# A hybrid SSD, pooling and expert kernel: TensorE makes a group's first z projection between the transpositions of its latent and its context tiles

## The edit

The wait for the context SiLUs stays where it was. Ahead of it, behind the fourth latent tile, TensorE now makes the group's first z projection, which was made behind the sixth tile. The second z projection stays behind the sixth tile. No other engine's program is touched, and no work is added or removed.

```diff
@@ -1010,6 +1010,7 @@
                 pe.wait_ge(e_ready, 2 * LAT * g)
                 for i, t in enumerate(TOKEN_ORDER):
                     if i == LAT:
+                        project_z(g, 0)
                         pe.wait_ge(xs_ready, CONVS * g + 6)
                     if i >= 2:
                         pe.wait_ge(tok_ready, TT * g + i - 1)
@@ -1099,7 +1100,6 @@
             for g in range(GROUPS):
                 more = g < GROUPS - 1
                 tokens(g)
-                project_z(g, 0)
                 project_z(g, 1)
                 states(g, 0, 4)
                 if more:
```

## What the kernel has to compute

```python
def ssd_inputs(h, in_w, conv_w, conv_b, dt_bias):
    proj = h @ in_w
    z = proj[..., :SSD_D_INNER]
    xbc = jax.nn.silu(dwconv(proj[..., SSD_D_INNER:SSD_D_INNER + SSD_CONV_DIM], conv_w, conv_b))
    ...
    return z, xs, bm, cm, dt

def ssd_states(xd, a_cs, bmc, init):
    decay = jnp.exp(a_cs[..., -1:] - a_cs)
    st = jnp.einsum('bcqgn,bgrcq,bcqgrp->bcgrpn', bmc, decay, xd)
    ...

def ssd_scan(x, dt, a_coef, bm, cm, init):
    xd, a, a_cs, bmc = ssd_prep(x, dt, a_coef, bm)
    st_in, st_fin = ssd_states(xd, a_cs, bmc, init)
    ...
    y_diag = jnp.einsum('bcgls,bgrcls,bcsgrp->bclgrp', cb, lmat, xd)
    y_off = jnp.einsum('bclgn,bcgrpn,bgrcl->bclgrp', cmc, st_in, jnp.exp(a_cs))
    return (y_diag + y_off).reshape(x.shape), st_fin

def ssd_output(y, xs, z, d, norm_w, out_w):
    y = y + d * xs
    y = rmsnorm(y * jax.nn.silu(z), norm_w)
    return y @ out_w
```

## Where the time went without the edit

| | before |
|---|---|
| median of 3 runs | 3362.11 us (3360.47 to 3369.73) |
| profiled execution | 3366.85 us, span 3365.1 us |
| TensorE (PE) busy | 3168.1 us, 94% |
| VectorE (DVE) busy | 2606.5 us, 77% |
| GpSimd (POOL) busy | 1413.6 us, 42% |
| ScalarE (ACT) busy | 1080.0 us, 32% |
| mean granted TensorE clock | 0.976 |

### One profiled run, no edit

The page is one execution under the profiler, slowest core; times in us unless marked ns, Lnnn a source line. Parts: engine busy times, 40 slices in busy tenths (PEclk is TensorE's granted clock), DMA queues, the critical chain, the costliest instruction groups (busy, mean ns, idle before and its releaser), DMA issues. The chain is left out here.

```text
span 3365.1 us, 37229 instructions
## 1 busy us (share of the span) xinstructions
PE 3168.1 (94%) x12568; PEld 2113.2 (63%) x12568; DVE 2606.5 (77%) x4959; ACT 1080.0 (32%) x2526; POOL 1413.6 (42%) x1341
## 2 busy tenths in 40 slices
PE   7999999979899989999899998899998999999998
PEld 2555555544688878766666343688888866656443
DVE  2688888870698979998799565498988998699665
ACT  3233334330121129600286002121119801188000
POOL 1233333320123445545755562023355545765653
PEclk9999999989999999999999999999999999999999
DMA  5223233231558999999999996367899999999997
GB/s 224 75 101 107 100 101 107 101 133 66 208 175 308 334 371 361 353 365 409 409 373 381 409 406 261 142 228 268 319 355 371 355 348 409 409 385 378 401 401 273
DMA packets 246720, 948.77 MB, mean 282 GB/s; under 512 B 28289, under 2 KB 28417, under 8 KB 241281
## 3 DMA queue, kind: packets, MB, share of 16 engines
q0 software_dynamic: 147456, 536.94, 42.0%
q1 hardware_dynamic: 95280, 380.09, 30.1%
q10 hardware_dynamic: 3792, 29.36, 2.3%
HBM read 939.99 MB, written 6.29 MB: 281 GB/s over the span
## 5 line engine op out<-in xcount | busy, mean ns | idle before, releaser
L539 POOL DMA_INDIRECT mod_row<-in_u,ids x512 | 623.2, 1217 | 1135.3 <-DVE dots L1746 677.8
L924 PE MATMUL psum<-h_d,u_blk 128*128 128x256 f32 x4096 | 924.1, 383 | 27.9 <-DMA u_blk<-in_ut 26.4
L1219 PE MATMUL psum<-v_blk,w_blk 128*128 128x512 f32 x2048 | 924.0, 601 | 23.2 <-DMA v_blk<-in_v 12.6
L924 PEld LDWEIGHTS psum<-h_d,u_blk 128*128 128x128 f32 x4096 | 777.1, 192 | 174.5 <-DMA u_blk<-in_ut 41.5
L1321 DVE SCALAR_TENSOR_TENSOR y_acc<-v_ring,wts,y_acc 128x1024 f32<-128x1024 f32 x508 | 653.9, 1287 | 156.8 <-DMA v_ring<-in_v,ids 151.0
L1746 DVE CUSTOM_DVE_ANT_0 mod_row<-mod_row,h_row 128x1024 f32<-128x1024 f32 x512 | 624.7, 1224 | 105.6 <-DMA mod_row<-in_u,ids 100.2
L547 POOL DMA_INDIRECT v_ring<-in_v,ids x512 | 580.3, 1133 | 247.9 <-issue 147.1
L1219 PEld LDWEIGHTS psum<-v_blk,w_blk 128*128 128x128 f32 x2048 | 381.7, 192 | 477.1 <-issue 397.3
L924 PE MATMUL psum<-h_t,w_blk 128*128 128x512 f32 (+3 forms) x1184 | 442.4, 531 | 5.2 <-ACT h_t L623 5.2
L810 ACT ACTIVATE w_blk<-psum 128x512 f32<-128x512 f32 x128 | 76.0, 594 | 869.0 <-PE psum L924 869.0
L924 PEld LDWEIGHTS psum<-h_t,w_blk 128*128 128x128 f32 (+1 forms) x1184 | 223.8, 192 | 196.4 <-issue 185.3
(11 more groups left out here) (229 smaller groups left out, 2958.1 us busy)
## 6 DMA issues: line engine op xcount, KB each, us to landing
u_blk<-in_ut SPq DMA_DIRECT2D x256, 512.0 KB, 6.7
v_blk<-in_v SPq DMA_DIRECT2D x256, 512.0 KB, 6.8
w_blk<-in_mod_wt SPq DMA_DIRECT2D x80, 512.0 KB, 3.4
w_blk<-in_q_w SPq DMA_DIRECT2D x12, 2048.0 KB, 8.2
w_blk<-in_xbc_w ACTq DMA_DIRECT2D x7, 2048.0 KB, 9.3
w_blk<-in_mod_w SPq DMA_DIRECT2D x4, 2048.0 KB, 17.8
w_blk<-in_out_w SPq DMA_DIRECT2D x4, 2048.0 KB, 7.7
mod_row<-in_u,ids POOLq DMA_INDIRECT x512, 8.0
```

Source lines behind the costliest of these rows:

```text
L539: pool.indirect_dma_start(u_buf[k % RING], None, a["u"], bass.IndirectOffsetOnAxis(ids[:, i:i + 1], 0)).then_inc(u_full[k % RING], 16)
L924: ins = mm(dst, lhs(j), rhs(j), start=(j == 0), stop=(j == k - 1))
L1219: ins = mm(psum[:, 4 + 2 * t + h, :], w_blk[:, V_SLOTS[i], t * P:(t + 1) * P], v_blk[:, k % DRING, h * 512:(h + 1) * 512], start=(i == 0), ...
```

## Forecast, written ahead of the run

The prediction took TensorE to bound the loop over the groups; 22 us for the covered wait plus 7 us for the clock made 29 us less, so 3333 us, between 3327 and 3343.

## On the chip

Change in run time: -1.0%.

The changed kernel takes 3328.88 us in the median (four runs, 3324.71 to 3332.89) against 3361.96 us before (four runs, 3360.47 to 3369.73). The ratio is 0.9895, with a 95% interval from 0.9881 to 0.9909, so 31 to 40 us less, and 33.1 us between the medians. That is somewhat more than the 29 us that the prediction summed up.

The account below looks back on a forecast made before the run.

Parts of the forecast that it names:

- the 29 us that the prediction summed up: Whole kernel: 22 us from the covered wait plus 7 us from the clock, 29 us less in all.
- the z projection covers the wait: TensorE before the context tiles: a 6.9 us projection covers the whole wait for ScalarE's SiLU, removing about 22 us.
- the fall of the clock would go with the idle time: TensorE's clock behind the idle stretch: falls in about five groups of eight vanish, some 8 us, of which 7 counted.
- The 0.65 that the prediction read: Seventh group, right behind the idle stretch: TensorE's granted clock falls to 0.65; about 5 us there cost some 1.7 us.
- VectorE could follow only just: VectorE before its recurrence: waits 3.10 us for the states, so can follow by 2.9 us with only 0.2 us to spare.
- GpSimd's products would hardly make the states wait: States behind the context transpositions: GpSimd's ten products keep up, so the states start about 2.9 us earlier and hardly wait.
- The prediction's way to be slower: GpSimd's products stretch to some 1.6 us, states wait every group, clock falls there: 3378 us; chance of slower 0.02.
- everything behind the loop would just start earlier: Work behind the loop over the groups: should just start earlier, with no term of its own in the sum.

## Looking back

### Why the prediction was right in its mechanism and where its sum fell short

The main cause of the gain is that TensorE no longer stands idle for ScalarE's SiLU of the context units: the loop over the groups is 31.4 us shorter (634.6 to 603.2 us, the same in two traces of each kernel), of the 33.1 us between the medians. With the order kept and the idle time only filled with useless matmuls the loop took 626.5 us. So of the 31.4 us 8.1 are the granted clock, which fell at this wait in five groups of eight and doesn't fall any more, and 23.3 are the covered wait itself.

- **That the z projection covers the wait, and that this gives about 22 us: right, and short by 1.3 us.** The prediction took TensorE's idle time before the context tiles, 21.9 us over eight groups, as what covering it gives. The projection takes 6.9 us, the wait was 2.9 us. When the wait was put ahead of the moved projection, the order of the work staying that of the changed kernel, the time was 3363.98 us (ratio 0.9998), all of the gain lost. A group without a fall of the clock went from 79.48 to 76.35 us, 3.1 us, not 2.9: in the trace, pieces of work that aren't parted by a wait overlap a little (in the last group the projection starts at 653.95 us, 0.16 us before the tiles ahead of it end), and the profile's idle time leaves that out. Seven times 3.13 us and 1.7 us in the first group, with its shorter wait of 1.5 us, less 0.3 us by which the end of the last group became longer, make the 23.3 us.
- **That the fall of the clock would go with the idle time, in about five groups and 1.7 us each: right, but then cut.** The prediction made some 8 us of it and counted 7, since VectorE had little slack. With the kernel's order kept and only the gap filled with useless matmuls, the loop became 8.1 us shorter and every group 79.48 us long, at a granted clock of 1.00 behind every one of these waits: 1.7 us in each of four groups and 1.4 us in the first. The cut had no ground, as the next point shows. The 0.65 that the prediction read is no level of its own: the clock changes between its two levels there, and 0.66 over 5 us is a mixture of 1.2 and 2.4 GHz.
- **That VectorE could follow only just: right as a reading of the last group, wrong as a limit.** VectorE waited 3.1 us for the states in the last group, but 5.0 us in those groups behind the first whose clock fell. Now it comes to the states 0.6 us after they end, but its next work for TensorE is far enough ahead: TensorE waits for VectorE only where it did before (4.4 us once, in the last group), and VectorE itself still waits 20.0 us over the loop for TensorE's later products, 19.6 us before. Slack at one wait was taken for the slack of the whole group.
- **That GpSimd's products would hardly make the states wait, with one z projection left behind the context tiles: right.** No states wait for GpSimd after the change. That the second projection must stay there is shown by the kernel with both z projections ahead of the context tiles: 3362.34 us, with states paced by GpSimd and a loop 30.4 us longer. The prediction's way to be slower, waits for GpSimd in every group, is thus real one step further on, but not with slower products: they became faster.
- **That everything behind the loop would just start earlier: not quite.** From the norm of the output to the first one-hot products of the expert layer it took 503.4 us in both traces before, 501.1 and 501.3 us after, a difference of 2 us that repeats. It goes with TensorE's short waits for loads of the expert weights in that stretch, 6.1 and 6.0 us in all before, 3.6 and 4.2 us after. Why these are shorter stays open. Nor does a shorter stretch need a shorter loop: with the wait put ahead of the moved projection, where the loop gained nothing, it took 501.2 us too, with waits for those loads of 7.3 us but 3.0 us less up to the first scores of the expert layer. Of the whole stretch behind the loop no more can be said: two traces of the unchanged kernel differ there by 9.0 us, two of the changed one by 3.8 us.

So the step that failed is the size of the terms in the sum 22 + 7 = 29 us, and not the mechanism. The covered wait was taken as the idle time alone, 22 us, and gave 23.3 us; the clock was cut from 8 to 7 us for a limit of VectorE that did not bind, and gave 8.1 us; what lies behind the loop was put at nothing, and two traces of each kernel show 2 us there. The loop thus gave 31.4 us, and the medians lie 33.1 us apart.

The Trainium skill, "TensorE: Matmul & The Clock Gate", section "What's actually happening", says that the throttled clock is TensorE's default, that activity releases it, and that the monitor behind it runs freely and doesn't start anew with a kernel. That one and the same wait may bring a fall or not agrees with these traces: of the seven waits of 2.9 us in the kernel before, four were followed by a fall and three were not. That the monitor doesn't start anew with a kernel they don't bear out: both traces of that kernel show the falls in the same groups. Behind the output projection, the kernels in which it starts at another time show falls of another length behind the same wait of 7.4 us; that this is the reason was not tested.

### What to carry to other kernels

Look for a regular idle stretch of the limiting engine and for independent work already in its order just behind it; moving this work into the gap costs nothing, as long as what was behind the gap can bear to come later by the difference. Find that bound from the rows of the engine that is fed next: here one projection behind the tiles covered GpSimd's products and none did not, and the second choice gave back nearly all of the gain. Add what the clock lost behind the gap, by the number of groups that show it, and don't shorten a term for an engine whose slack is used up at one wait only.

### What the runs showed of the hardware that was not expected

- **An idle stretch on TensorE costs more than its length, but not every time.** Of the seven waits of 2.9 us, four in the kernel before and five in the kernel with the wait put ahead of the moved projection cost another 1.7 us of slower clock, and the others nothing. Which groups it hits repeated from one trace of the kernel before to the next (the loop 634.6 us twice). A shorter wait brought a fall as well: the first group's wait of 1.5 us, a little behind another of 1.3 us, cost 1.4 us (granted clock 0.81 within it and 0.71 over the 5 us behind it), while waits of 1.4, 0.3 and 0.3 us for GpSimd in every group but the first, in the kernel with both projections between, brought none.
- **GpSimd's products got faster by being moved.** The same ten float32 multiplications of 128x256 took 10.13 us in the last group before and 7.78 us after. VectorE was busy for 7.80 us of the first stretch and 5.73 us of the second, much the same share; what it ran beside them differs. Here are the stretches of the products, before and after:

```profile
687.16:697.29 10.13, 10.13 (x25) 4.56 (x24) 7.80 (x10) 3.45 (x5) 10.13 (x10) 1.00 0.62 206
```

```profile
662.28:670.06 7.78, 7.78 (x23) 4.19 (x22) 5.73 (x8) 4.73 (x10) 7.78 (x10) 1.00 0.55 194
```

  Per product that is 1.01 and 0.78 us. Single products tell more. In all eight traces, the 150 of 640 products that met no VectorE instruction took 0.60 to 0.62 us. The 120 that began while VectorE was at a two-input pass over 128x1024 elements, and had most of it still beside them, took 1.59 us in the median. The slowing goes both ways: such a pass took 1.22 us without GpSimd and 1.62 us in the median beside the products in the kernel before. In the last group four products of ten took over 1.1 us before and one after. The Trainium skill, "GPSIMD Engine Reference", section "Specifications", says that GpSimd shares its SBUF interfaces with VectorE and contends with VectorE's instructions that have two inputs in SBUF. The numbers agree, but no run took VectorE's work away, so it is shown by what ran together and not by a change. A duration of GpSimd read at one place holds only for what VectorE does there.
